# Decayed queries transposed by VectorE in 32x32 blocks and carried by plain transfers, with queries projected two chunks ahead

**Profile.** How to read it: one execution, slowest core, us unless ns; L and a number is a source line. 1 busy time by engine, 2 the same in 40 slices (tenths; PEclk the granted TensorE clock), 3 DMA queues, 4 the chain that set the end, 5 groups by cost and what they waited for, 6 DMA issues and landing times.

```text
span 892.0 us, 15005 instructions; the slowest of 8 cores (889.3 to 892.0 us)
## 1 busy us (share of the span) xinstructions
PE 813.2 (91%) x4785; PEld 405.2 (45%) x4872; DVE 456.6 (51%) x1090; ACT 390.1 (44%) x682; POOL 336.0 (38%) x372
## 2 busy tenths in 40 slices
PE   0079999999987999999999999999999999999996
PEld 0045445555544454545444444444444444444443
DVE  2458525787677867658524423443265511343336
ACT  3589646888567555546442221222122211122122
POOL 0136423655567754545410213212242233232333
PEclk9999999999999999999999999999999999999998
DMA  7988942230191000001210573345007070035143
GB/s 245 286 271 196 212 96 84 78 107 11 22 160 35 4 7 5 7 4 25 46 26 1 104 133 48 58 84 96 1 1 142 13 178 0 9 110 166 36 154 141
DMA packets 23426, 75.81 MB, mean 85 GB/s; under 512 B 2859, under 2 KB 9131, under 8 KB 21686
## 3 DMA queue, kind: packets, MB, share of 16 engines
q0 software_dynamic: 5328, 27.27, 18.6%
q1 hardware_dynamic: 18022, 47.59, 16.4%
HBM read 93.72 MB, written 8.39 MB: 114 GB/s over the span
## 4 chain that ended last, share of the span: by engine, by line
PE 81%; ACT 6%; DVE 4%; DMA 4%; issue 3%; SPq 1%; POOL 1%; DVEq 0%; ACTq 0%; POOLq 0%
PE P L350 66%; PE P L727 6%; DMA wt<-ada_w 4%; ACT tm L928 3%; PE P L383 2%; PE P L432 2%; PE P L405 1%; DVE vb L1241 1%; ACT st L920 1%; PE P L493 1%; PE P L595 1%; PE P L604 1%; DVE cm L1249 1%; PE P L517 1%; PE P L596 0%
## 5 line engine op out<-in xcount | busy, mean ns | idle before, releaser
L350 PE MATMUL P<-xmt,vb 128*128 128x512 bf16 x1251 | 281.1, 379 | 4.7 <-DVE wt L1327 2.0
L350 PEld LDWEIGHTS P<-xmt,vb 128*128 128x128 bf16 x1280 | 124.5, 98 | 152.6 <-issue 3.9
L350 PE MATMUL P<-wt,xmt 128*128 128x512 bf16 x667 | 156.0, 382 | 5.4 <-ACT xmt L784 3.8
L350 PE MATMUL P<-xmt,wt 128*128 128x512 bf16 x488 | 115.9, 379 | 2.4 <-ACT tm L928 0.9
L1513 POOL TENSOR_TENSOR kz<-tm,wt 128x1024 bf16<-128x1024 f32 x16 | 45.7, 2857 | 161.6 <-DVE wt L1327 161.6
L350 PEld LDWEIGHTS P<-wt,xmt 128*128 128x128 bf16 x688 | 65.3, 98 | 78.7 <-issue 6.8
L350 PEld LDWEIGHTS P<-xmt,wt 128*128 128x128 bf16 x512 | 48.8, 98 | 55.1 <-issue 1.8
L1346 DVE SCALAR_TENSOR_TENSOR tm<-tm,P 128x512 f32<-128x512 f32 x32 | 22.0, 688 | 88.1 <-PE P L350 88.1
L1529 POOL TENSOR_TENSOR st<-st,tm 128x512 bf16<-128x512 bf16 x32 | 39.8, 1244 | 66.3 <-DVE tm L1346 66.3
L1290 DVE TENSOR_TENSOR wt<-P,wt 128x512 f32<-128x512 f32 x32 | 22.2, 693 | 81.3 <-ACT wt L956 81.3
L350 PE MATMUL P<-vb,wt 128*128 128x512 bf16 x256 | 61.7, 387 | 1.3 <-DVE wt L1290 1.3
(11 more groups left out here) (178 smaller groups left out, 1168.6 us busy)
## 6 DMA issues: line engine op xcount, KB each, us to landing
kz<-x SPq DMA_DIRECT2D x24, 512.0 KB, 7.6
wt<-x SPq DMA_DIRECT2D x24, 512.0 KB, 4.7
vb<-w_conv POOLq DMA_DIRECT2D x16, 512.0 KB, 10.2
out<-wt SPq DMA_DIRECT2D x15, 512.0 KB, 3.6
st<-ada_w SPq DMA_DIRECT2D x2, 2048.0 KB, 14.3
wt<-ada_w SPq DMA_DIRECT2D x2, 2048.0 KB, 29.2
vb<-w_mix POOLq DMA_DIRECT2D x8, 512.0 KB, 11.4
cm<-rope SPq DMA_DIRECT2D x33, 64.0 KB, 3.7
```

What stands on the lines that cost most here:

```text
L350: ins = e.matmul(pf(b)[:, 0:wid], lhsT=lhs_(k), rhs=rhs_(k), start=(k == 0), stop=(k == 7))
```

**Timings so far.**

| | before |
|---|---|
| median of 3 runs | 893.67 us (892.85 to 893.73) |
| profiled execution, its own time | 893.61 us |
| its span on the slowest core (all cores) | 892.0 us (889.3 to 892.0) |
| TensorE busy | 813.2 us, 91% of the span |
| VectorE, ScalarE, GpSimd busy | 456.6, 390.1, 336.0 us |
| granted TensorE clock, mean of a core | 0.995 to 0.997 |
| chain of work that ended last, TensorE's share | 81% |

**Reference program.**

```python
scores = einsum('bhnid,bhnjd->bhnij', qc, kc) * dmask        # inside a chunk
inner  = einsum('bhnij,bhnjv->bhniv', scores, vc)
q_dec  = exp(log_gamma * (idx + 1))
cross  = einsum('bhnid,hi,bhndv->bhniv', qc, q_dec, s_prev)  # with the state before the chunk
ret    = inner + cross      # forward, plus the same backward on the flipped sequence
y_b    = (silu(zb) * groupnorm(ret)) @ w_b
```

**Change tried.** GpSimd writes the decayed queries as `[128, 4, 8, 32]`: a slot `j` holds 32 columns of all eight heads (slots 0 and 1 with the forward decay, 2 and 3 with the backward one), by four instructions where there were two. VectorE transposes that tile in place, in blocks of 32x32. SyncE then issues 16 transfers a chunk, one for each block of 32 tokens and each slot; a transfer moves 32 partitions of 8 runs of 32 bf16 values into its place in `qdT`. TensorE's transposes and ScalarE's copies are taken out. The projection of a chunk's queries, and its rotation and decay, move one chunk earlier, and the PSUM banks follow.

```diff
@@ fillers: banks @@
-            qbank[n + 1 if n else 1] = 5 if n else 7
+            qbank[n + 2] = 5
...
-            if n < NCH - 1:
-                qbank[n + 1] = bank()
+            if n < NCH - 2:
+                qbank[n + 2] = bank()
@@ tiles @@
-        qfb = at(TMP + 12288, [128, 8, 128], BF16)
-        qf_1 = at(EX + 4096, [128, 8, 128], BF16)
+        qfb = at(TMP + 12288, [128, 4, 8, 32], BF16)
+        qf_1 = at(EX + 4096, [128, 4, 8, 32], BF16)
@@ TensorE: query_t (8 transposes) and its calls removed; likewise ScalarE's copy @@
             def scores(n):
-                e.wait_ge(S["qdT_a"], n + 1)
+                e.wait_ge(S[f"tq{n % 2}"], 256 * (n // 2 + 1))
...
                 scores(n)
-                if 0 < n < NCH - 1:
-                    query(n + 1)
+                if n < NCH - 2:
+                    query(n + 2)
...
-                if n + 1 < NCH:
-                    query_t(n + 1)
@@ VectorE @@
+            def query_t(n):
+                e.wait_ge(S["qfb"], n + 1)
+                rows_ = (qfb if n else qf_1).rearrange("p j h f -> p (j h f)")
+                e.transpose(out=rows_, in_=rows_).then_inc(S["qT"], 1)
...
             rstates(1)
+            query_t(0)
             query(1)
...
                 ins.then_inc(S["PT"], 1)
-                if 0 < n < NCH - 1:
-                    query(n + 1)
+                if n < 1:
+                    query_t(1)
+                if n < NCH - 2:
+                    query(n + 2)
                 fill(FILL[n][0])
                 factors(n)
+                if n < NCH - 2:
+                    query_t(n + 2)
@@ GpSimd @@
                 elif n >= 2:
-                    e.wait_ge(S["qt_mm"], n)
-                decayed(qfb if n else qf_1, q_rb if n else q_r1, qdec).then_inc(S["qfb"], 1)
+                    e.wait_ge(S[f"tq{(n - 1) % 2}"], 256 * ((n - 1) // 2 + 1))
+                dst = qfb if n else qf_1
+                src = (q_rb if n else q_r1).rearrange("p h (j f) -> p j h f", j=2)
+                for j in range(4):
+                    ins = e.tensor_tensor(out=dst[:, j], in0=src[:, j % 2],
+                                          in1=qdec[:, 8 * (j // 2):8 * (j // 2) + 8].unsqueeze(2).broadcast_to([128, 8, 32]), op=ALU.mult)
+                ins.then_inc(S["qfb"], 1)
...
-                if 0 < n < NCH - 1:
-                    query(n + 1)
+                if n < NCH - 2:
+                    query(n + 2)
@@ SyncE @@
+            def queries_t(n):
+                e.wait_ge(S["qT"], n + 1)
+                if n >= 2:
+                    e.wait_ge(S["ret_mm"], 2 * (n - 1))
+                for i in range(4):
+                    for j in range(4):
+                        e.dma_start(out=qdT[n % 2][32 * j:32 * j + 32, :, 32 * i:32 * i + 32], in_=(qfb if n else qf_1)[32 * i:32 * i + 32, j]).then_inc(S[f"tq{n % 2}"], 16)
+            query_table(2)
+            queries_t(0)
+            queries_t(1)
             for n in range(2, NCH):
-                query_table(n)
+                if n + 1 < NCH:
+                    query_table(n + 1)
+                queries_t(n)
```

More of the change, by code:

```diff
@@ L122 @@
 SEMAPHORES = (
-    "consts dpn adaf0 adaf1 adaf2 adaf3 wk wq wv wzb wgb wb gate_w wo_w fnw_row gate_row out_a out_b "
[1 row of a table added]
     "xc0 xc1 xc2 xc3 xc4 xc5 xc6 xc7 rope0 rope1 rope2 rope3 rope4 rope5 "
     "slab0 slab1 slab2 slab3 xn0 xn1 xn2 xn3 xn4 xn5 "
-    "vec_t mod_mm tok_t okey g_mm ksum_mm ck cv kvc gst k_mm v_mm kv_mm kt_mm q_mm qt_mm sc_mm ret_mm rt_mm zb_mm gb_mm wb_mm "
+    "vec_t mod_mm tok_t okey g_mm ksum_mm ck cv kvc gst k_mm v_mm kv_mm kt_mm q_mm sc_mm ret_mm rt_mm zb_mm gb_mm wb_mm "
     "hcg_mm halo_mm bgza_mm gate_mm ga_mm wa_mm out_mm "
-    "tab_a cast_a sq xs aff_a ksum gtmp ck_sb cv_sb F0 v_sb stf kT_sb qdT_a Fst norm rt_sb sz sig h_sb hh cv0 sza sg esq "
-    "tab_d cast_d mod aff_d okey_cs okey_r xmTh gT R0 key_cs key_r R q_cs q_r Fadd PT bn bna var8 mean8 b1 mix_b "
+    "tab_a cast_a sq xs aff_a ksum gtmp ck_sb cv_sb F0 v_sb stf kT_sb Fst norm rt_sb sz sig h_sb hh cv0 sza sg esq "
+    "tab_d cast_d mod aff_d okey_cs okey_r xmTh gT R0 key_cs key_r R q_cs q_r qT Fadd PT bn bna var8 mean8 b1 mix_b "
     "cgh_z cgh cgh_h c1 conv t1 scR gate wo_s td res y "
@@ L511, in query @@
                 held[QBANK[n]] = (("q_cs", n + 1),)
[L513 to L519, removed]
             def zb(tb, c, b):
@@ L565, in pe @@
             zb(0, 0, 3)
-            query_t(0)
             kv(0)
@@ L895, in gate_b @@
                 e.activation(out=sig[c % 4], in_=pf(b), func=AF.Tanh, scale=0.5).then_inc(S["sig"], 1)
-            def query_t(n):
-                e.wait_ge(S["qt_mm"], n + 1)
-                e.activation(out=qdT[n % 2], in_=pb(0).rearrange("p (a b) -> p a b", a=8), func=AF.Copy).then_inc(S["qdT_a"], 1)
             def fill(groups):
```

**Effect.** New time over old: 1.0949, so slower.

The changed kernel takes 979.79 us (median of 3, 978.59 to 1015.95) against 893.67 us: 1.0949 times the time before, with a 95% interval of 1.0915 to 1.0983.

What follows compares the result with a forecast made beforehand. TensorE was taken to pace the chunk loop, with a ring through the single decayed tile delaying early chunks. Early chunks +25 us, start +7 and late gain -8 made some +24 us: 918 us, range 893 to 965.

Steps and rivals of the forecast that it cites:

- the 10 us for a chunk's transfers: SyncE's queue in the chunk loop: sixteen transfers a chunk, at least about 7 us by issues and landing, estimated 10 us.
- the ring of 13.9 us: Chunk loop, single decayed tile: transfers 10 us, GpSimd 2.1, VectorE's transpose 1.2, hand-overs 0.6, before the tile is rewritten.
- the 7 us for the collision at the start: Chunk 0: weight loads fill the queues, so its scores move from 247 to about 254 us.
- 25 plus 7 minus 8: Whole kernel: early chunks +25 us by chunk 4, start 7 us, late chunks' gain 8 us; some +24 us.
- this sensitivity: Late chunks: any microsecond by which the ring exceeds 14 us costs a further 12 us.
- Twelve chunks gain 0.65 us each: Late chunks on TensorE: the eight transposes leave, saving 0.65 us a chunk, 8 us over twelve chunks.

**Why the prediction was wrong.**

The forecast was 918 us with a range of 893 to 965; the time is 979.79. Direction and mechanism were right in the main. The steps that failed are its two largest terms: the 10 us for a chunk's transfers, with the ring of 13.9 us built on it (measured 11.6 to 12.7 us and mostly 15.4 to 16.6 us), and the 7 us for the collision at the start (measured 30.5 us). The scores of chunk 4 were forecast about 25 us later than before; they came 57 us later. The sum, "25 plus 7 minus 8", has a slip besides: the 25 is already made up of 7 us at the start and four chunks of 4 to 5 us, so the 7 is counted twice. Without the slip the forecast would have been some 7 us further off.

**What the kernel pays for.** Of the 86 us more, about 54 come from issuing 16 transfers in a row for each chunk, most of it by way of the ring through the single decayed tile, and about 22 are the collision of the first chunk's transfers with the weight loads. With 4 transfers a chunk of the same bytes and runs in all, the kernel took 926.07 us, 53.7 less; with one eighth of the two loads 958.04 us, 21.8 less; with both 903.65 us, 76.1 less. Giving the decayed queries a second tile, with all 16 transfers kept, brought 937.61 us, 42.2 less. That is the main cause, shown from both sides: fewer issues open the ring, and so does taking away the wait in it. The 42 us are the ring's; the rest of the 54 is what a row of 16 issues costs even without the ring, 4.5 us at the first scores and 7 us in the steps. Only the kernel with the second tile still computes the reference: four transfers put values at wrong places, and a kernel with an eighth of the loads leaves out most of two weights.

**"A chunk's transfers take 10 us in all"** was mis-sized. An issue was taken at 0.33 to 0.385 us, as for the rope tables. Here it takes 0.585 to 0.612 us with a short gap, a row of 16 mostly takes 10.2 to 11.3 us, and from its start to GpSimd's next decay mostly 11.6 to 12.7 us pass. Why an issue takes so long stays open: the first of a row, after a pause, already takes 0.585 us, so the kind of transfer counts, but a rope table's own issue rose from 0.33 to 0.53 us when it came right behind such a row. I had allowed for the many short runs on the DMA engines; that was not it. Between 295 and 378 us the queue's 22,480 packets took 16.1% of 16 engines' 83 us, 9.5 ns each, and the engines were idle most of the time. The Trainium skill, "DMA: Bandwidth & Descriptors", section "Bandwidth", gives about 10.5 ns for a packet as the floor of a small load from HBM that GpSimd issues; the 9.5 ns here, from SBUF to SBUF, are a tenth below it. The same page's section "SWDGE vs HWDGE vs iDMA" says, under "Issuing engines are not separate DMA queues", that the issuing engine's time is usually small beside the transfer; for a single transfer here it is 0.6 us beside 1.9 us from issue to landing, but over a row of 16 the issues are the larger part, 10.2 to 11.3 us, and the measurement decides.

**"Together 13.9 us, so the ring just fits the late chunks"** fails with it: 11.6 to 12.7 us of transfers, 2.33 of decay (2.1 forecast), 1.25 of transpose (1.2) and the hand-overs make mostly 15.4 to 16.6 us. So the late chunks lose too: from chunk 5 to chunk 15 they take on average 16.4 us instead of 14.7. The forecast had named this sensitivity, 12 us for each microsecond of the ring above 14, but put it into the range and not into the sum. In the late chunks it reaches TensorE mainly through VectorE, a way that the forecast did not name: VectorE stands at the transpose in its own order (53.4 us in all, waiting for GpSimd) while other work stands behind it, for which TensorE then waits up to 4.2 us at a time; that the queries are two chunks ahead doesn't help there. Where it does reach TensorE directly, in the first chunks, the wait for the transfers is 2.9 to 5.8 us a chunk.

**"Scores of chunk 0 move to about 254 us"** was the second term: they came at 277.5. The collision with the weight loads was seen, but nothing was charged for it beyond the 10 us of a chunk's transfers. While the loads ran, a single issue took up to 18.2 us and the batch 32.2 us; the same batch took 10.55 us with an eighth of the loads. In that stretch 288 packets of the loads filled 76.5% of the engines' 34 us, 1.4 us each, against 4,352 packets of the transfers in 8.3%, 10 ns each. The Trainium skill, "DMA: Bandwidth & Descriptors", section "Queues, rings and completion order", says that an engine takes turns between queues packet by packet. No run here shows the order of single packets, so how the long packets held up the short ones stays open. TensorE idled meanwhile, and its granted clock fell from 1.00 to 0.50 (2.4 to 1.2 GHz) between 250 and 260 us; it was 0.80 on average from 277 to 378 us. What that added by itself was not measured apart.

**"Twelve chunks gain 0.65 us each"** was too much as well. With the transfers out of the way the late steps are 14.3 us instead of 14.7, so what left TensorE was worth 0.4 us a chunk. The 0.65 us were read from the weight-load side, which overlaps with the matmuls beside it; on the matmul side the eight transposes of the kernel before hold up the next group by 338.18 - 337.73 = 0.45 us:

```profile
337.73 0.61 PE L517 MATMUL P<-cm,tm 128*128 128x128 bf16 x8
338.18 2.10 PE L350 MATMUL P<-xmt,wt 128*128 128x512 bf16 x9
```

And VectorE's 1.25 us, counted only inside the ring, cost time of its own in the first five chunks, where VectorE paces: without it, and with the ring and the collision reduced, those five steps take 51.2 us, with it 59.1, and the time is 896.2 instead of 903.65 us. So even freed of both main costs the change isn't a gain: 1.0091 times the time before with the transpose, 1.0008 without it. These kernels load less than the kernel before, which was not run with reduced loads, so the last two ratios are bounds in the change's favour.

Not settled: what sets the issue time, the share of the clock, the part of the two quarter-size decays more per chunk (2.33 us, against two halves of 1.04), and whether the two-chunk lead costs anything by itself, since it was not run with TensorE's transposes.

**What to carry to other kernels.**

Here a transfer split into many small ones was priced by its row of issues on the issuing engine and not by its bytes, at an issue time that had to be read from such a row and not from another transfer; write down the whole loop from the buffer's release to its next release and compare it with the shortest stage it must hide behind. Work taken from the busiest engine is worth what its neighbours in that engine's order can't overlap, here 0.4 us where the weight-load row shows 0.65, and what replaces it must not stand in front of other work in the order of an engine that paces another stage. Before a transfer is put on a critical path, look what else is in the queues at that moment: the first batch here took 32.2 instead of 10.6 us.

**What the runs showed of the hardware.**

- The issue time on SyncE did not go by the size of the transfer. After a pause it was 0.33 us for a rope table from HBM (64 KB, 128 rows of 512 bytes), 0.585 us for 32 partitions of 8 runs of 64 bytes from SBUF (16 KB) and 0.59 us for 128 such partitions (64 KB). Behind other issues it was 0.53 us for the same rope table after a row of 16, 0.60 us after a row of four, and 0.66 us for the 64 KB from SBUF. Whether the shape, the source or what stands ahead sets it was not separated.
- Transfers from SBUF to SBUF in runs of 64 bytes cost 9.5 to 10 ns a packet on the engines, and a landing of 1.9 us (16 KB) or 2.4 us (64 KB).
- Behind two 2 MB loads on the other queue, a 16 KB transfer landed after up to 26.8 us, a 64 KB one after up to 27.6 us.
- VectorE transposes 128x1024 bf16 values in 32x32 blocks in 1.25 us.
